# First tile alone at the start, router work regrouped, last tile on all partitions: one step of a hybrid layer on one core

**Profiler page.** The page is one execution under the profiler, slowest core; times in us unless marked ns, Lnnn a source line. Parts: engine busy times, 40 slices in busy tenths (PEclk is TensorE's granted clock), DMA queues, the critical chain, the costliest instruction groups (busy, mean ns, idle before and its releaser), DMA issues.

```text
span 1528.1 us, 31346 instructions
## 1 busy us (share of the span) xinstructions
PE 1477.8 (97%) x13231; PEld 1042.9 (68%) x13231; DVE 646.4 (42%) x1205; ACT 390.5 (26%) x875; POOL 111.4 (7%) x102
## 2 busy tenths in 40 slices
PE   6999999999999999999999999899999999999995
PEld 4776667777776777776667757577776777777751
DVE  5222877875635777634531134421121121211228
ACT  2112444343323544335521002011111111111111
POOL 3000113122010000000000000000000000000000
PEclk9999999999999999999999999999999999999998
DMA  7677475663345445564676558399999999999965
GB/s 230 157 175 177 119 201 169 129 205 111 107 116 156 113 114 146 191 185 118 188 265 192 148 196 348 131 400 416 414 413 400 414 415 410 409 408 410 415 270 148
DMA packets 155913, 371.60 MB, mean 243 GB/s; under 512 B 101564, under 2 KB 110156, under 8 KB 138112
## 3 DMA queue, kind: packets, MB, share of 16 engines
q1 hardware_dynamic: 123504, 340.38, 63.8%
q10 hardware_dynamic: 26416, 15.41, 3.4%
q0 software_dynamic: 5856, 13.85, 2.7%
HBM read 324.78 MB, written 50.64 MB: 246 GB/s over the span
## 4 chain that ended last, share of the span: by engine, by line
PE 85%; DVE 7%; DMA 3%; ACT 2%; DVEq 2%; issue 1%; ACTq 1%; SPq 0%
PE PS L554 27%; PE PS L1027 14%; PE PS L879 9%; PE PS L995 8%; PE PS L1046 7%; PE PS L584 4%; PE PS L1000 2%; DVE region L1420 2%; PE PS L917 2%; PE PS L592 1%; PE PS L1011 1%; DVE region L1427 1%; DMA region<-w_in 1%; ACT L1105 1%; PE PS L979 1%
## 5 line engine op out<-in xcount | busy, mean ns | idle before, releaser
L554 PE MATMUL PS<-h0T,region 128*128 128x320 f32 x1840 | 520.5, 438 | 3.0 <-ACTq L1125 2.0
L554 PEld LDWEIGHTS PS<-h0T,region 128*128 128x128 f32 x1840 | 344.0, 190 | 150.1 <-issue 13.2
L1105 ACT ACTIVATE region<-PS 128x9 f32<-128x9 f32 (+6 forms) x407 | 148.5, 383 | 700.4 <-PE PS L554 328.1
L1027 PE MATMUL PS<-region 128*64 128x512 f32 x1024 | 229.2, 592 | 1.0 <-issue 1.0
L1027 PEld LDWEIGHTS PS<-region 128*64 128x64 f32 x1024 | 134.4, 137 | 85.8 <-issue 13.8
L1420 DVE TENSOR_TENSOR region<-region 128x256 f32<-128x256 f32 (+8 forms) x209 | 125.6, 621 | 104.8 <-ACTq L1145 83.1
L879 PE MATMUL PS<-region 128*128 128x320 f32 x512 | 138.3, 433 | 0.5 <-DMA region<-wo 0.4
L995 PEld LDWEIGHTS PS<-region,h 128*128 128x128 f32 x1024 | 119.2, 192 | 26.4 <-issue 26.3
L995 PE MATMUL PS<-region,h 128*128 128x128 f32 x1024 | 128.1, 278 | 0.3 <-issue 0.3
L879 PEld LDWEIGHTS PS<-region 128*128 128x128 f32 x512 | 97.1, 190 | 41.3 <-issue 1.1
L1105 ACT ACTIVATE region<-region 128x256 f32<-128x256 f32 (+9 forms) x164 | 84.1, 536 | 157.1 <-DMA region<-projected 37.5
(11 more groups left out here) (185 smaller groups left out, 1134.2 us busy)
## 6 DMA issues: line engine op xcount, KB each, us to landing
region<-moe_w SPq DMA_DIRECT2D x64, 2048.0 KB, 12.5
region<-moe_w SPq DMA_DIRECT2D x64, 1024.0 KB, 10.3
region<-w_in SPq DMA_DIRECT2D x115, 512.0 KB, 5.8
region<-wo SPq DMA_DIRECT2D x32, 512.0 KB, 3.8
projected<-region ACTq DMA_DIRECT2D x65, 167.5 KB, 4.0
expert_rows<-region SPq DMA_DIRECT2D x20, 512.0 KB, 7.2
region<-expert_rows SPq DMA_DIRECT2D x4, 2048.0 KB, 13.6
region<-projected SPq DMA_DIRECT2D x10, 768.0 KB, 6.4
```

Source lines behind the costliest of these rows:

```text
L554: last = mm(PS[:, 6 + i % 2, 0:NTOK], WR[:, i, k, :], H0T[:, k, :], start=(k == 0), stop=(k == KT - 1))
L1027: last = mm(PS[tiles(i), 2, :], XE[:, k, tiles(i)], W13[r][i][:, k * 512:k * 512 + 512], start=(k == 0), stop=(k == KT - 1))
L1105: return nc.scalar.activation(out, in_, f, **kw)
```

**Timings so far.**

- median of 3 runs: 1532.13 us (1531.68 to 1535.53)
- profiled execution: 1529.97 us, span 1528.1 us
- TensorE busy: 1477.8 us
- VectorE, ScalarE, GpSimd busy: 646.4, 390.5, 111.4 us
- mean granted clock of TensorE: 0.994
- read from memory, written: 324.78 MB, 50.64 MB

**Reference program.**

```
h  = LN(x)
u  = h @ w_in                                    # 115 column tiles of 128
m  = sum_i sigmoid(gate_i) * (mixer_i(u) @ wo_i) # linear attention, RWKV-7, Mamba-2
h  = LN(alpha*h + m @ w_out)                     # ln1
s  = sigmoid(h @ w_router)                       # 64 experts in 8 groups of 8
group score = sum of the two largest of a group; the best 4 groups stay
e  = the 8 best experts in them; weights s[e] / sum * 2.5
moe = sum_e weight_e * (silu(h @ w1_e) * (h @ w3_e)) @ w2_e  + the shared expert
y  = LN(alpha*h + moe)                           # ln2
LN(x) = (x - mean(x)) / sqrt(var(x) + 1e-5) * g + b, over the 1024 features
```

**Patch.** The opening: tiles 1 and 2 are loaded by two transfers, tile 2 without its empty rows (VectorE clears them). VectorE's order becomes `spread(0)`, `centred(0)`, `spread(1)`, `centred(1)`, `spread(2)`, `centred(2)`. ScalarE takes two roots, evicts tile 0, and takes the third root then. TensorE projects tile 0 for the first two weight tiles alone (`first_part`, columns 0 to 127), turns tile 2 in between by plain matmuls with the identity, and does the columns 128 to 319 when the rest of `H0T` is in.

The norms: subtract, scale, weigh and add become two fused operations, (x - mean) * g and then * rstd + b, the first of them ahead of the wait for the root.

The router: group maxima of tiles 1 and 2 are taken ahead of tile 0's scores, `logits(0)` stands in the middle of `shared_hidden(1)`, and the shared product ahead of the reciprocal and the gates. In `hidden` the wait for `x_right` stands after the fourth step.

The tail: tile 2 lies on 128 partitions (features 0 to 511 on the lower 64, the rest on the upper), its halves share their statistics by two small copies, and its output leaves in two transfers.

```
-            sp.dma_start(H0[:, 1:, :], x[:, 1:, :]).then_inc(sem("x_rest"), 16)
+            sp.dma_start(H0[:, 1, :], x[:, 1, :]).then_inc(sem("x_rest"), 16)
+            sp.dma_start(H0[0:64, 2, :], x[0:64, 2, :]).then_inc(sem("x_last"), 16)
...
+            sp.wait_ge(sem("scaled"), TT3)
+            for h in range(2):
+                sp.dma_start(io['out_y'][2, 0:64, 512 * h:512 * h + 512], head(ACC, h)[:, 2, 0:512]).then_inc(sem("y_out"), 16)
...
+            def first_part(i, cols):
+                for k in range(KT):
+                    last = mm(PS[:, 6 + i, cols], WR[:, i, k, :], H0T[:, k, cols], start=(k == 0), stop=(k == KT - 1))
+                return last
+
-            for t in range(TT3):
+            for t in range(2):
                 pe.wait_ge(sem("h_ready"), t + 1)
...
+            pe.wait_ge(sem("tile_moved"), 2)
+            pe.wait_ge(sem("weights_in0"), 16)
+            first_part(0, slice(0, 128))
+            pe.wait_ge(sem("h_ready"), TT3)
+            for k in range(KT):
+                last = mm(bank(4 + k // 4, 4, 128)[:, k % 4, 0:64], H0[0:64, 2, k * 128:k * 128 + 128], ID[0:64, 0:64],
+                          start=True, stop=True)
+            last.then_inc(sem("h_turned"), 1)
+            pe.wait_ge(sem("weights_in1"), 16)
+            first_part(1, slice(0, 128))
             pe.wait_ge(sem("h0T_ready"), EVICTED)
             pe.wait_ge(sem("consts_in"), 16)
-            with pe.Fori(0, PRE // RING) as m:
+            for i in range(2):
+                first_part(i, slice(128, NTOK)).then_inc(sem("tile_done"), 1)
+            for i in range(2, RING):
+                project(0, i)
+            with pe.Fori(1, PRE // RING) as m:
...
-            shared_hidden(1, later)
+            shared_hidden(1, later, range(KT // 2))
             logits(0)
+            shared_hidden(1, later, range(KT // 2, KT))
...
                 pe.wait_ge(sem("x_left"), n + 2)
-                pe.wait_ge(sem("x_right"), n + 1)
                 pe.wait_ge(sem(f"weights_in{r}"), loads * 32 + 16 * mixer_loads(r))
                 for k in range(KT):
+                    if k == KT // 2:
+                        pe.wait_ge(sem("x_right"), n + 1)
...
             for t in range(TT3):
                 w = 128 if t < 2 else 64
+                if t == 1:
+                    root(RS[:, 2:3], "ln_var", TT3, "ln_rstd")
                 act.wait_ge(sem("h_turned"), t + 1)
...
+                if t == 0:
+                    nc.scalar.sem_inc(sem("tile_moved"), 2)
...
+            act.wait_ge(sem("ln_in"), 96)
+            for h in range(2):
+                a_(head(LN2H, h), head(LN2, h)[:, :, 512 * h:512 * h + 512], ACT.Copy)
             act.drain().then_inc(sem("ln_rstd"), 1)
+            root(RS2, "ln_var", 2 * TT3 + 1, "ln_rstd")
...
+                stt(X[:, t, :], X[:, t, :], MV[:, t, 0:1], g, sub, mul)
+                dve.drain()
                 dve.wait_ge(sem("ln_rstd"), n_ln)
-                ts(X[:, t, :], X[:, t, :], MV[:, t, 0:1], RS[:, t:t + 1], sub, mul)
-                dve.drain()
-                tt(X[:, t, :], X[:, t, :], g, mul)
-                dve.drain()
-                tt(X[:, t, :], X[:, t, :], b, add)
+                stt(X[:, t, :], X[:, t, :], RS[:, t:t + 1], b, mul, add)
...
+            dve.memset(H0[64:128, 2, :], 0.0)
...
             spread(0)
-            dve.wait_ge(sem("x_rest"), 16)
-            spread(1)
             dve.wait_ge(sem("affine_turned"), 1)
             dve.tensor_copy(GB, PS[:, 6, 0:16])
             centred(0)
+            dve.wait_ge(sem("x_rest"), 16)
+            spread(1)
+            centred(1)
+            dve.wait_ge(sem("x_last"), 16)
             spread(2)
-            centred(1)
             centred(2)
...
-            dve.wait_ge(sem("scores"), TT3)
-            tt(SBI, SCO, RB.unsqueeze(1).to_broadcast([128, TT3, NE]), add)
-            dve.drain()
-            for t in range(TT3):
-                for g in range(NG):
-                    dve.max(TOP[:, t, g, :], SBI[:, t, 8 * g:8 * g + 8])
+            for a, e in ((1, TT3), (0, 1)):
+                dve.wait_ge(sem("scores"), TT3 - a)
+                tt(SBI[:, a:e], SCO[:, a:e], RB.unsqueeze(1).to_broadcast([128, e - a, NE]), add)
+                dve.drain()
+                for t in range(a, e):
+                    for g in range(NG):
+                        dve.max(TOP[:, t, g, :], SBI[:, t, 8 * g:8 * g + 8])
...
             ts(CNT3, CNT3, 1e-30, None, mx)
-            dve.drain()
+            dve.wait_ge(sem("shared_silu"), 1)
+            tt(SHID, SHID, PS[:, 6:8, 0:NTOK], mul)
+            dve.drain().then_inc(sem("shared_act"), 1)
+            nc.vector.sem_inc(sem("shared_free"), 2)
             dve.reciprocal(CNT3, CNT3)
...
+                dve.bn_stats(BN2[:, 2, 0, :], ACC[:, 2, 0:512])
+                dve.drain()
+                dve.tensor_copy(BN2[0:64, 2, 1, :], BN2[64:128, 2, 0, :])
+                dve.tensor_copy(BN2[64:128, 2, 1, :], BN2[0:64, 2, 0, :])
...
+            for t in (1, 0, 2):
+                x = ACC[:, t, :] if t < 2 else ACC[:, 2, 0:512]
+                gb = LN2 if t < 2 else LN2H
+                if t == 2:
+                    dve.wait_ge(sem("ln_rstd"), 2 * TT3 + 2)
+                stt(x, x, MV2[:, t, 0:1], gb[:, 0, :], sub, mul)
+                dve.drain()
+                if t == 1:
+                    dve.wait_ge(sem("ln_rstd"), 2 * TT3 + 2)
+                stt(x, x, RS2[:, t:t + 1], gb[:, 1, :], mul, add)
+                dve.drain().then_inc(sem("scaled"), 1)
```

More of the change, by code:

```diff
@@ L212, in hybrid_layer @@
         PLACE, INFO, SIL, GA = take(3, NE), take(3, 2 * NE), take(256), take(2)
-        TKI, BN2, MV2, RS2, NM2 = take(2), take(3, 2, 6), take(3, 2), take(3), take(3)
+        TKI, BN2, MV2, RS2 = take(2), take(3, 2, 6), take(3, 2), take(3)
         CNT, FLAGW = take(1), take(1)
@@ L217, in hybrid_layer @@
         LN1 = Y
+        LN2H = shaped(XE.rearrange("p a b -> p (a b)"), 2, 512)
         at[0] = 36864
@@ L239, in sum_rows @@
             e.drain()
-            e.tensor_tensor(ACC[0:w, t, :], ACC[0:w, t, :], rw[:, 0], ALU.add)
+            if t < 2:
+                e.tensor_tensor(ACC[:, t, :], ACC[:, t, :], rw[:, 0], ALU.add)
+            else:
+                e.tensor_copy(ROWS[k][64:128, 0, 0:512], rw[:, 0, 512:D])
+                e.drain()
+                e.tensor_tensor(ACC[:, 2, 0:512], ACC[:, 2, 0:512], ROWS[k][:, 0, 0:512], ALU.add)
             return e.drain()
@@ L536, in _ @@
                     rows_in(k)
-            for k, t in enumerate((1, 0, 2)):
-                w = 128 if t < 2 else 64
+            for k, t in enumerate((1, 0)):
                 sp.wait_ge(sem("scaled"), k + 1)
-                sp.dma_start(io['out_y'][t, 0:w], ACC[0:w, t, :]).then_inc(sem("y_out"), 16)
-            sp.wait_ge(sem("y_out"), 16 * TT3)
+                sp.dma_start(io['out_y'][t], ACC[:, t, :]).then_inc(sem("y_out"), 16)
+            sp.wait_ge(sem("scaled"), TT3)
+            for h in range(2):
+                sp.dma_start(io['out_y'][2, 0:64, 512 * h:512 * h + 512], head(ACC, h)[:, 2, 0:512]).then_inc(sem("y_out"), 16)
+            sp.wait_ge(sem("y_out"), 16 * (TT3 + 1))
         @block.tensor
@@ L935, in _, with shared_hidden @@
             w13 = shaped(W13[1][1], KT, 512)
-            def shared_hidden(f, cols):
-                for k in range(KT):
+            def shared_hidden(f, cols, ks=range(KT)):
+                for k in ks:
                     last = mm(PS[:, 4 + f, cols], w13[:, k, f * 128:f * 128 + 128], H0T[:, k, cols],
@@ L1048, in down @@
                 last.then_inc(sem("pair_done"), 1)
-            back = ((0, 1), (4, 7), (2, 3))
+            back = ((0, 1), (4, 7), (2, 2))
             def combine(t, p, first=False, last=False):
@@ L1406, in _ @@
                         steady(n, b % 2, False)
-            act.wait_ge(sem("ln_var"), 2 * TT3 + 1)
-            a_(RS2, RS2, ACT.Sqrt)
+            act.wait_ge(sem("ln_in"), 96)
+            for h in range(2):
+                a_(head(LN2H, h), head(LN2, h)[:, :, 512 * h:512 * h + 512], ACT.Copy)
             act.drain().then_inc(sem("ln_rstd"), 1)
-            for t in (0, 2):
-                w = 128 if t < 2 else 64
-                a_(NM2[0:w, t:t + 1], NM2[0:w, t:t + 1], ACT.Copy, scale=RS2[0:w, t:t + 1])
-                act.drain()
-                a_(ACC[0:w, t, :], ACC[0:w, t, :], ACT.Identity, scale=RS2[0:w, t:t + 1], bias=NM2[0:w, t:t + 1])
-                act.drain().then_inc(sem("ln_rstd"), 1)
+            root(RS2, "ln_var", 2 * TT3 + 1, "ln_rstd")
         @block.vector
@@ L1978, in _ @@
             dve.drain()
-            dve.wait_ge(sem("shared_silu"), 1)
-            tt(SHID, SHID, PS[:, 6:8, 0:NTOK], mul)
-            dve.drain().then_inc(sem("shared_act"), 1)
-            nc.vector.sem_inc(sem("shared_free"), 2)
             ts(TIE3[:, 0:2], CHO[:, 0:2], -1e4, 1e4, mul, add)
@@ L2080, in stats @@
             def stats(t):
```

(15 more changed lines are left out.)

28 lines of the change are left out of this document (2 added, 26 removed).

**Estimate beforehand.** TensorE, busy 97% of the span, bounds the kernel, with VectorE alone setting the tail. Gains 4.2 + 7.5 + 0 + 2.9 = 14.6 us take the profiled 1529.97 to 1515.4, or 1517.5 for a median; range 1512 to 1523.5.

**Outcome.** Faster: a run takes 1.1% less time than it did.

The changed kernel takes **1515.72 us** in the median of 4 runs (1515.46 to 1516.36), against 1532.67 (1531.68 to 1535.53) for the kernel before on the same chip: ratio 0.9886, 95% interval 0.9871 to 0.9900. The forecast was 1517.5, within 1512.0 to 1523.5. The profiled execution took 1515.74 (span 1513.9), forecast 1515.4.

A forecast was written before the change was run, and what follows sets the result against it.

The forecast's parts named there:

- The opening: Start of the kernel: tile 0 centred before tile 1's statistics, projection split, so tile 1 is done 4.2 us earlier.
- GpSimd's cover: Opening: tile 2's move under GpSimd's 14.85 us done by 34.1, TensorE wanting that bank at 35.2; cover 1 us.
- the 0.4 named for that case: Opening: without that cover, the next tile waits up to 0.4 us (4.7 less 4.28).
- The router: Expert choice and shared product earlier, down projection at full clock, wait before first `hidden` gone: 7.5 us gained.
- No slow clock: Router's down projection: clock stays full with some 0.3 us idle, 8.6 instead of 11.57 us, gaining 2.95.
- The 0.95 of `x_right`: Router's end: the 0.99 us wait before the first `hidden` goes, counted as 0.95 in the sum.
- The rival that the clock still falls: Router: small records and 0.3 us idle still lower the clock, losing 2.95 us, 1520.5; chance 0.12.
- The pairs: `hidden` of the expert pairs: the moved wait for x's right half changes nothing, 0 us; pairs still 16.2 apart.
- the rival of 1548: Pairs: the wait in mid-`hidden` empties the weight queue, 0.99 us for each of 31 pairs, 1548; chance 0.03.
- The tail: End of the kernel: tile 2 on 128 partitions, fused norms, two output transfers; 2.9 us gained, ends 1.5 and 3.6.
- The head: Tail: tile 2's addition and statistic 1.3 us less, against a drain, two copies and a branch; net 0.7.
- the fused part: Tail after the reciprocal: no wait for the root and fused norm operations, 2.25 us gained.

The follow-up runs named there:

- the single steps: Changed kernel with the choice of experts, the shared product, or the wait for x's right half put back as before, one each: 1522.66, 1519.46 and 1517.52 us.

**Why the prediction was right.**

The mechanisms were right in all three places, and the sum, 14.6 forecast against 14.2 in the profiled executions, is close in its terms too.

- **The opening** (4.2 forecast; 4.1 measured at the start of the first mixer's stage, 4.4 at the output projections). Right: the first part of tile 0 near 13.4 (14.28), the third projection near 26.6 (26.38). Two of its numbers missed and made up for each other. Tile 1's load was put at 6.5, with all up to 7.9 hidden; it landed at 8.81, no earlier than twice the bytes did in the profile before, and so its root, ScalarE's evictions and the first part came 0.9 late. The slow records ended near 16.6, earlier than 18.0: the turn of tile 2 takes 2.00 for 16 from its first record, the fast rate. That the two made up for each other is luck. In the six kernels that entered 0.5 to 1.0 us earlier the first part took 3.36 to 3.79, and full width came 0.6 earlier to 0.2 later: little of an earlier start is kept. The granted clock reads 1.00 in these windows, before and after; that the clock is what is slow here is read off the spacing of the records alone, which is twice that of the later ones.
- **GpSimd's cover.** The thin 1 us was used up, since its load let it start only at 22.52 instead of 20.50. One weight load waited 0.59 for ScalarE's move at 39.5, and TensorE's lead on before fell from 4.48 to 4.14, close to the 0.4 named for that case. Three kernels with the same opening lost 0.8 to 1.2 in such waits, so 0.4 is no bound.
- **The router** (7.5 forecast, 7.4 measured). 3.6 for the earlier down projection: 3.64. No slow clock: right; 24 records took 8.97 instead of 8.6, so 2.6 were gained there, not 2.95. The 0.95 of `x_right`: the wait of 0.99 is gone, worth 1.16 by the second pair. The rival that the clock still falls was given 0.12; the single steps show how near it was, as idle times of 1.66 and 2.10 bring it back and 0.52 does not. The prediction had one row to argue from, with 3.9 of idle in 6.1, and could not know that.
- **The pairs** (0 forecast, 0.0 measured from the second to the last). The moved wait empties nothing; the rival of 1548 is out.
- **The tail** (2.9 forecast, 2.3 measured). The head gained 0.56 for 0.7, because of the gap of 0.43 behind the copies; the fused part 1.8 for 2.25, because an operation on 1024 columns takes 1.28, not 1.23, and one on 512 0.75, not 0.69. The price of a fused operation is close to that of an addition, 1.28 against 1.22 without gaps. The Trainium skill's halved throughput ("Vector Engine (DVE) Microarchitecture Reference", section 7) shows nowhere in these rows: by it, as an estimate, 1024 columns would take about twice as long.
- **The median** fell by 17, more than the 14.2 of the profiled executions, and that it lies within the range does not make this part of the forecast. Part of it is that the profiled execution before took only 1529.97, where its medians are 1532.1 to 1534.6. Where a longer execution of it loses time one other profile shows: 4.7 of 5.2 us between 150 and 375 us, in the stage with the pauses. The changed kernel's profile has one pause of 0.59 there, and its runs spread 0.9. That the rest of the 17 comes from this is likely and not shown. The places of the pauses moved with the 48 more matmuls in the code ahead of them, and no step of the prediction had that. Its size in the median isn't settled: kernels with the new opening that paused 2.2 to 2.5 us in the profile came to 1517.4 and 1518.9.

**What to carry to other kernels.**

A chain of short waits on the busiest engine is worth more than its length where the clock falls after it: price the slow records behind the wait too, and shorten the idle time until little is left, since half of it gone can leave the whole loss (here 2.10 of 3.9 left all of it, and 0.52 none). Read a change's worth from landmarks within one trace against another before the medians: an edit that adds instructions moves all later code, and a pause far from the edit can come or go with that. Half a load does not land in half the time when the other half is issued right behind it.

**What the runs showed of the hardware that was not expected.**

- TensorE can stop within an unrolled group without any wait, 0.3 to 2.8 us, at places that moved with the position of the code; each ended 2.3 to 3.3 us after a packet of instructions had started. The six longest came with more than 3000 packets under 512 B in the 7 us ahead. A pause of 1.4 us was followed by a granted clock of 0.56 in the next 2 us.
- A drain with nothing to wait for took 0.07 to 0.08 us on TensorE: 105 of them ended 8.25 us after the start, 105 others took 7.7.
- Two loads of 512 KB issued 0.5 us apart landed at 8.2 and 9.4 us, 6.1 and 6.8 after their issue, and from 6 to 8 us the DMA engines were busy 0.55 and 0.22 of the time.
- At the router the granted clock stayed at 1.00 (2.4 GHz) across 0.52 us of idle, and fell to 0.50 (1.2 GHz) behind 1.66 and 2.10.
